# Result rows of the first three token tiles gathered in two passes around the overflow block

**Profiler page.** One profiled execution on the slowest core, in us unless ns is written; L12 is line 12 of the kernel. 1 busy time (PEld: TensorE's weight loads), 2 busy tenths in 40 slices (PEclk: granted clock), 3 DMA queues, 4 the chain that ended last, 5 costly groups with the idle time before them and its releaser, 6 DMA issues.

```text
span 2048.6 us, 38041 instructions
## 1 busy us (share of the span) xinstructions
PE 1976.5 (96%) x15458; PEld 1121.0 (55%) x15458; DVE 992.1 (48%) x1739; ACT 558.7 (27%) x1011; POOL 416.3 (20%) x381
## 2 busy tenths in 40 slices
PE   7999999999899999999999999999899999999997
PEld 6476655756434445454445554565566666666653
DVE  3434553455576753586656765444632222222225
ACT  4123231433576221143123421143011111111113
POOL 0304333325252004003000243000011111111113
PEclk9999999999999999999999999999999999999999
DMA  9221230212525012980030411202699999999997
GB/s 398 86 83 37 68 108 26 98 30 84 180 103 175 31 65 74 244 198 1 0 123 11 144 42 56 91 32 75 250 373 399 404 405 412 407 402 413 405 411 273
DMA packets 114572, 369.74 MB, mean 180 GB/s; under 512 B 22920, under 2 KB 58152, under 8 KB 91696
## 3 DMA queue, kind: packets, MB, share of 16 engines
q1 hardware_dynamic: 67520, 280.37, 35.1%
q0 software_dynamic: 20976, 69.23, 11.1%
q10 hardware_dynamic: 25984, 18.91, 2.9%
HBM read 319.17 MB, written 58.07 MB: 184 GB/s over the span
## 4 chain that ended last, share of the span: by engine, by line
PE 86%; DVE 7%; ACT 3%; issue 2%; POOL 1%; DMA 1%; DVEq 0%; ACTq 0%; POOLq 0%; SPq 0%; PEldq 0%
PE bank L760 19%; PE bank L1641 16%; PE bank L753 13%; PE bank L970 9%; PE bank L1651 8%; PE bank L996 2%; PE bank L1056 2%; ACT work L1751 2%; PE bank L1171 1%; PE bank L1632 1%; DVE work L2293 1%; PE bank L828 1%; DVE O L2293 1%; PE bank L1394 1%; PE bank L1164 1%
## 5 line engine op out<-in xcount | busy, mean ns | idle before, releaser
L1751 ACT ACTIVATE work<-bank 128x512 f32<-128x512 f32 (+5 forms) x246 | 123.0, 519 | 327.8 <-PE bank L760 96.1
L1751 ACT ACTIVATE work<-work 128x1024 f32<-128x1024 f32 (+5 forms) x200 | 158.8, 805 | 170.2 <-DVEq L158 114.6
L1751 ACT ACTIVATE HT<-bank 64x256 f32<-64x256 f32 (+1 forms) x150 | 67.8, 452 | 468.1 <-PE bank L1641 303.4
L753 PE MATMUL bank<-slots,HT 128*128 128x512 f32 (+2 forms) x576 | 184.1, 475 | 2.0 <-ACT HT L1751 1.5
L1641 PE MATMUL bank<-slots,HT 128*32 128x256 f32 x3136 | 172.4, 379 | 2.2 <-DVE HT L3152 1.3
L1641 PE MATMUL bank<-work,HT 128*32 128x256 f32 x3072 | 168.7, 379 | 0.0
L3158 DVE TENSOR_TENSOR HT<-HT,bank 64x256 f32<-64x256 f32 x97 | 41.2, 424 | 259.7 <-ACT HT L1751 254.9
L3277 POOL TENSOR_TENSOR work<-work 128x1024 f32<-128x1024 f32 (+1 forms) x64 | 111.9, 1748 | 239.7 <-DVEq L158 160.7
L1641 PEld LDWEIGHTS bank<-slots,HT 128*32 128x32 f32 x3136 | 103.0, 110 | 68.5 <-DMA slots<-in_w_e_up_dram 1.4
L753 PEld LDWEIGHTS bank<-slots,HT 128*128 128x128 f32 x576 | 98.3, 190 | 76.6 <-issue 71.2
L1641 PEld LDWEIGHTS bank<-work,HT 128*32 128x32 f32 x3072 | 101.2, 110 | 64.6
(11 more groups left out here) (356 smaller groups left out, 3114.7 us busy)
## 6 DMA issues: line engine op xcount, KB each, us to landing
slots<-in_w_e_gate_dram SPq DMA_DIRECT2D x34, 1024.0 KB, 9.6
slots<-in_w_e_up_dram SPq DMA_DIRECT2D x34, 1024.0 KB, 12.2
slots<-in_w_e_down_dram SPq DMA_DIRECT2D x17, 2048.0 KB
work<-in_w_e_gate_dram SPq DMA_DIRECT2D x32, 1024.0 KB
work<-in_w_e_up_dram SPq DMA_DIRECT2D x32, 1024.0 KB
work<-in_w_e_down_dram SPq DMA_DIRECT2D x16, 2048.0 KB
y_of_slot<-masks POOLq DMA_DIRECT2D x1, 19712.0 KB, 105.7
slots<-in_w_in_dram SPq DMA_DIRECT2D x8, 2048.0 KB, 8.9
```

What stands on the lines that cost most here:

```text
L753: ins = pe.matmul(bank, lhsT, rhs, start=(n == 0), stop=(n == len(pairs) - 1))
L1751: return act.activation(o, i, f, bias=bias, scale=scale, **more)
```

**Starting point.**

| what | us |
|---|---|
| median of 3 runs | 2050.01 |
| lowest, highest | 2047.39, 2053.05 |
| the profiled execution, its own time | 2050.37 |
| its span in the trace | 2048.6 |
| PE busy | 1976.5 |
| DVE busy | 992.1 |
| ACT busy | 558.7 |
| POOL busy | 416.3 |

**Task.**

```python
top_v, top_i = lax.top_k(e_in, TOP_K)            # 2 of 32 experts for each token
...
hb = jax.nn.silu(xb @ w_g[e]) * (xb @ w_u[e])    # for each block of tokens of one expert
return hb @ w_d[e]
...
y = y_pad[dest] * gates[order][:, None]
out = jnp.zeros((t, d)).at[token_idx[order]].add(y)
...
return rms_norm_2(x, norm_final)                 # x = x + out
```

**Modification.** POOL waits for the main stores of the last two experts (`y_stored`, `last_stored`) and issues the six gathers of token tiles 0, 1 and 2 ahead of the spare loop, with `slot_id` and a bound at the last main row, so that ids of spare rows are skipped. Behind `moe_over` it issues six gathers for the same tiles again, with `spare_id`, in which ids of main rows are moved out of bounds, so that only spare rows are fetched; then the ten gathers of tiles 3 to 7 as before. The waits for tiles 0 to 2 ask for 64 instead of 32. DVE makes `spare_id` with two more operations beside `slot_id`.

```diff
@@ program
+        spare_id = ctx.enter_context(nc.sbuf_tensor("spare_id", [P, 2 * NT], U32))
+        TWICE = 3
@@ PE
-                pe.wait_ge(combined[i][0], combined[i][1] + 32)
+                pe.wait_ge(combined[i][0], combined[i][1] + (64 if i < TWICE else 32))
@@ DVE, gates_and_slots
                 copy(slot_id[:, :], SLOT)
+                ts(BEYOND, SLOT, float(EXPERTS * CAP), BEYOND_Y, ALU.is_lt, ALU.mult)
+                line(dve.tensor_tensor(spare_id[:, :], SLOT, BEYOND, ALU.add))
@@ DVE, result stage
-                    dve.wait_ge(combined[i][0], combined[i][1] + 32)
+                    dve.wait_ge(combined[i][0], combined[i][1] + (64 if i < TWICE else 32))
@@ POOL
             pool.wait_ge(tokens_turned, EXPERTS + 1)
+
+            def result_rows(i, x, rows, ids, **bound):
+
+                pool.indirect_dma_start(YG[2 * i + x], None, rows,
+                                        bass.IndirectOffsetOnAxis(ap=ids[:, x * NT + i:x * NT + i + 1], axis=0), **bound)\
+                    .then_inc(combined[i][0], 16)
+
+            for x in range(2):
+                pool.wait_ge(y_stored[x], 64 * (EXPERTS // 2 + 1))
+                pool.wait_ge(last_stored[x], 8 * EXPERTS)
+            for i in range(TWICE):
+                for x in range(2):
+                    result_rows(i, x, y_dram, slot_id, bounds_check=EXPERTS * CAP - 1, oob_is_err=False)
             with pool.If(spare > 0):
...
             pool.wait_ge(moe_over, 1)
             for i in range(NT):
                 for x in range(2):
-                    pool.indirect_dma_start(YG[2 * i + x], None, y_dram,
-                                            bass.IndirectOffsetOnAxis(ap=slot_id[:, x * NT + i:x * NT + i + 1], axis=0))\
-                        .then_inc(combined[i][0], 16)
+                    if i < TWICE:
+                        result_rows(i, x, y_dram, spare_id, bounds_check=EXPERTS * CAP + SPARE * TG - 1, oob_is_err=False)
+                    else:
+                        result_rows(i, x, y_dram, slot_id)
```

**Predicted.** Result gathers bound the old kernel's end; after the change, TensorE waiting for the row gather. Lateness 10.2, absorption -2.9, clock +2.3, tail -1.1 gave 8.45 on 2050.37: 2058.8 us. Own range 2054.5 to 2063, given range down to 2053.

**Effect.** About level: a run takes 0.50% more time than it did.

| | before | changed |
|---|---|---|
| median us (runs) | 2050.01 (5) | 2060.44 (5) |
| lowest, highest | 2047.39, 2053.05 | 2059.03, 2064.35 |
| profiled span | 2048.6 | 2058.2 |

The ratio is 1.0050, 95% interval 1.0034 to 1.0067: slower by 10.4 us in the medians, where the forecast said 8.8 more than the median.

The account below looks back on a forecast made before the run.

Parts of the forecast that it names:

- (a): POOL's early gathers wait for the last expert's stores; the first leaves at 2003.6, bounds 1999.6 and 2004.
- (b): Six gathers on POOL ahead of the spare loop's row gather take 7.7 us; it issues at 2012.5 instead of 2001.07.
- (c): The row gather, behind 3.15 MB of the same queue, lands at 2015.3; other end 2021.
- (d): TensorE turns the block 10.2 us late; waits absorb 2.9, lowered clock costs 2.3; last sum ends at 2050.0.
- (e): Tail after the last sum: 8.15 us less 1.1, as the last store meets an empty queue; end at 2057.05.
- (f): POOL behind the spare loop: six near-empty second passes cost 7.7 us; stores end at 2052.8, 4.2 later, not the bound.
- R1: Rival: the gather queue alone decides and TensorE catches up; 4.2 later, 2054.6; chance 0.10.
- (g): The rest: spare stores sharing engines with gathers, DVE's diagonals and two added operations cost nothing; uncovered, 0.4.
- R2: Rival: handing gathers over on POOL is cheap and the row gather overtakes them; about 2050.4, not slower; chance 0.08.
- R3: Rival: the row gather lands at 2021, TensorE 5.7 later yet, end near 2064; chance 0.06.
- R4: Rival: the early gathers leave at 1999.6, everything 4 us forward, end at 2054.8; chance 0.05.

Follow-up runs that it names:

- e2: Changed kernel with twelve more idle products on TensorE between the spare block's down products and the row-gather wait: median 2064.21 us, ratio 1.0053, stage 55.2.
- e1: Changed kernel without its second pass, only the ten full gathers issued behind the release: median 2062.36 us, ratio 1.0058, stage 57.2.
- e5: Kernel of e4 without its second pass: median 2050.00 us, ratio 1.0002, stage 46.4.
- e4: Changed kernel with the spare loop's first row gather issued ahead of the wait and the six early gathers: median 2056.35 us, ratio 1.0029, stage 50.0.
- e8: Kernel of e4 with only tile 0 in two passes: median 2052.21 us, ratio 1.0018, stage 47.5.
- e3: Changed kernel with no tile in two passes, so POOL's wait stays but no early gathers: median 2052.91 us, ratio 1.0007, stage 45.1.
- e7: Kernel of e4 with two tiles in two passes, tile 2's full gathers between the second passes: median 2056.69 us, ratio 1.0034, stage 48.5.

**Why the prediction was right, point by point.**

The direction, the cause and the time (2058.8 forecast, 2060.44 measured, inside the range) held. The stage, however, is 3.1 us longer than the forecast's (45.4 + 8.45 = 53.8 against 57.0). Step by step, all from the start of the down products:

(a) First early gather at +1.7, forecast +0.4: mis-sized by 1.3. The last main store landed 0.7 later than taken (1995.26 + 6.64 = 2001.90), and from the landing to the issue it took 0.98, not 0.3. What fills it is not shown.

(b) The six gathers stood 1.32 apart and took 7.6 in all, forecast 7.7. The row gather left at +10.7, forecast +9.3; 0.3 of the difference is its own setup, 1.42 behind the copy.

(c) It landed 3.25 us after issue, forecast 2.8. The 3.15 MB were in fact nearly through, as worked out.

(d) The turn came at +14.0, forecast +12.1: the sum of (a) to (c). The clock took 0.66 in the turn and 3.06 in the idle products, 3.7, where 2.3 was taken with a bound of 3.4: outside the bound. The slow stretch lasted through both. By e2 the clock is worth some 2.3 at the last sum and 1.8 at the end of the stage, in one execution, with the median against it. The absorption was larger than the 2.94 of the rows: from first to last sum it took 22.8 before and 19.1 now, 3.7 less. So the last sum ended at +49.3, forecast +46.8: 1.9 from the turn, 1.4 from the clock, 0.8 back by absorption.

(e) The tail was 7.65, forecast 7.05: the last half-tile stores did go out at once, but ACT started tile 7's square 1.4 us after the last sum, because it and DVE work through the tiles in order and had become late with tile 5. The forecast had TensorE as the last bound; the chain names DVE's additions. Not seen beforehand. The sum hardly suffered from it: from the start of the first sum to the end of the span it took 30.9 before and 26.7 now, 4.2 less, where the forecast took off 2.94 and 1.1. The same 26.7 stand in e1 and e5: once the gathered rows are there in time, ACT and DVE, which work through the tiles in order, set the end from the first sum on.

(f) Second passes took 1.30 each, as taken. The release of POOL was the turn, and the first store left at +42.7 where 2040.5 (+37.3) was forecast: 5.4 late: 3.3 because POOL's first issue behind the loop came at +16.6 and not at +13.3, 0.9 in the six second passes with their one slow issue, and 1.3 because it took 17.6 us from the first of the ten full gathers to the first store instead of 16.3. It was not the bound, as said: e1 took the second passes out, and the stage stayed. R1's value for the queue path alone, 4.2 us over before, looks like e4's 4.6, but its terms are not e4's: there POOL's first issue behind the loop came 2.5 us earlier than (f) has it, the six second passes took 8.6 instead of 7.7, and the ten full ones 18.2 instead of 16.3. (f) priced every gather at its quickest and left out issues like the two of 1.94 and 1.96 us that the trace before has among its 16. They are about the difference between its own balance (9 us out, 7.7 and 7.3 in, which makes 6.0) and its 4.2. (g) said that the spare store's lateness does not matter: true in the changed kernel, wrong as soon as the order is mended.

Of the other rivals, R2 wanted gathers that hold POOL for under 0.6 us (1.0 measured) and a turn before 2010, R3 a row gather that lands 8.4 us after its issue (3.25), R4 a first early gather at 1999.6 (2002.88). None of them happened.

On the clock, the Trainium skill's warning against idle gaps between bursts ("TensorE: Matmul & The Clock Gate", "Why this matters for your kernels") agrees with the PEclk of 0.50 from 2009 on. On sharing, the Trainium skill's page "DMA: Bandwidth & Descriptors" ("Queues, rings and completion order") says that each DMA engine takes turns between the queues that have work. The spare store's 6.6 us for 3.3 in e4 agrees with it, and so does e8 (4.5 beside two gathers); no run separates this cause from another.

That the total came so near is partly luck. The sum was low by 3.1 us inside the stage, by one execution of each kernel, and only 1.6 low in the time: the execution in the changed trace reached the stage 2.0 us earlier than the one before.

**What to carry to other kernels.**

Work put into an idle resource goes into somebody's queue: before moving transfers forward, list what they are put ahead of on the issuing engine, and who waits for that. Here six gathers went ahead of one small one, and the engine with the least slack (some 3.5 us, by e3) waited for it. A second pass that moves no data still costs its issue, 1.3 us each, so splitting a stage that is bound by transfer can only pay while the queue stays full behind it; e7 tried that with two tiles and still lost. And a stage length, taken from an anchor just ahead of the change, leaves out what differs before it, but it is one execution: e2 and e7 show it and the median telling different things.

**What the runs showed of the hardware that was not expected.**

An indirect gather whose rows are all out of bounds holds POOL as long as a full one (0.99 to 1.01 us, against 0.99 to 1.04 for a full one with a bound and 0.95 without), and it still puts packets on the queue: 864 packets with 0.00 MB for six such gathers, 144 each. Single issues of 1.4 to 2.0 us appear in every trace, among empty ones too (1.78); what they wait for stays open. And 0.13 MB of stores from ACT, done in 3.3 us alone, took 4.5 beside two of POOL's gathers (e8) and 6.6 beside six (e4).
